# Attention's row sums added one block at a time into two accumulator halves, folded once per sweep; own tiles moved from 2, 5, 8, 11 to 3, 6, 9, 12

**Profiler page.** One profiled execution on the slowest core, in us unless ns is written; L12 is line 12 of the kernel. 1 busy time (PEld: TensorE's weight loads), 2 busy tenths in 40 slices (PEclk: granted clock), 3 DMA queues, 4 the chain that ended last, 5 costly groups with the idle time before them and its releaser, 6 DMA issues.

```text
span 2732.5 us, 54891 instructions; the slowest of 8 cores (2708.7 to 2732.5 us)
## 1 busy us (share of the span) xinstructions
PE 2546.5 (93%) x17846; PEld 1180.6 (43%) x17963; DVE 1895.4 (69%) x1689; ACT 1643.7 (60%) x1738; POOL 543.4 (20%) x462
## 2 busy tenths in 40 slices
PE   4888777799999999999999999999999999999999
PEld 1333333544444444444444444444455554444444
DVE  4666658669788889888889888885521257744981
ACT  3555458478888888888888888873211124421440
POOL 3545447100000000000000000002433223431440
PEclk8999999788999999999999999999999999999999
DMA  8777750712012030210203011021074344764654
GB/s 169 204 205 221 208 153 1 156 31 71 25 36 59 7 87 3 59 36 25 71 2 82 13 48 48 13 49 38 1 111 48 31 98 55 95 101 90 87 70 115
DMA packets 236861, 206.36 MB, mean 76 GB/s; under 512 B 110128, under 2 KB 191408, under 8 KB 236336
## 3 DMA queue, kind: packets, MB, share of 16 engines
q0 software_dynamic: 92368, 70.04, 19.0%
q1 hardware_dynamic: 144224, 132.80, 16.7%
HBM read 217.77 MB, written 46.66 MB: 97 GB/s over the span
## 4 chain that ended last, share of the span: by engine, by line
PE 75%; DVE 12%; issue 6%; ACT 2%; DMA 2%; POOL 2%; SPq 1%; DVEq 0%; ACTq 0%; POOLq 0%
PE psum L334 31%; PE psum L879 8%; DVE big L1447 7%; PE psum L883 6%; PE psum L881 6%; PE psum L900 6%; PE psum L909 6%; PE psum L1142 5%; DVE big L1438 3%; ACT big L1152 2%; POOL big L1878 1%; PE psum L918 1%; PE psum L919 1%; DMA big<-xkv 1%; PE psum L922 1%
## 5 line engine op out<-in xcount | busy, mean ns | idle before, releaser
L1152 ACT ACTIVATE big<-psum,big 128x1024 bf16<-128x1024 f32 (+3 forms) x1134 | 1202.8, 1111 | 409.2 <-PE psum L334 233.3
L334 PE MATMUL psum<-big 128*128 128x512 bf16 (+4 forms) x5687 | 1076.1, 344 | 123.3 <-DVE big L1525 44.3
L1447 DVE TENSOR_TENSOR big<-big 128x2048 f32<-128x2048 bf16 (+4 forms) x512 | 1108.1, 2170 | 60.7 <-ACT big L1152 12.2
L334 PEld LDWEIGHTS psum<-big 128*128 128x128 bf16 x5775 | 507.3, 98 | 678.6 <-issue 192.5
L1152 ACT ACTIVATE big<-psum 128x512 f32<-128x512 f32 (+4 forms) x371 | 279.0, 781 | 478.4 <-PE psum L334 431.0
L879 PE MATMUL psum<-big 64*128 64x512 bf16 x1024 | 391.6, 382 | 32.6 <-ACT big L1152 15.3
L880 PE MATMUL psum<-big 64*128 64x512 bf16 x1024 | 396.7, 387 | 0.0
L1438 DVE SCALAR_TENSOR_TENSOR big<-psum,big 128x1023 f32<-128x1023 f32 (+5 forms) x435 | 354.7, 842 | 59.6 <-ACT big L1152 31.8
L882 PE MATMUL psum<-big 64*128 64x512 bf16 x1024 | 392.5, 383 | 0.0
L884 PE MATMUL psum<-big 64*128 64x512 bf16 x1024 | 392.4, 383 | 0.0
L883 PE MATMUL psum<-big 64*128 64x512 bf16 x1024 | 391.7, 383 | 0.0
(11 more groups left out here) (94 smaller groups left out, 1812.3 us busy)
## 6 DMA issues: line engine op xcount, KB each, us to landing
big<-wup POOLq DMA_DIRECT2D x44, 512.0 KB, 6.1
big<-xkv POOLq DMA_DIRECT2D x16, 1024.0 KB, 11.8
kT_keep<-big SPq DMA_DIRECT2D x64, 256.0 KB, 5.1
v_keep<-big SPq DMA_DIRECT2D x64, 256.0 KB, 5.8
big<-kT_keep SPq DMA_DIRECT2D x64, 256.0 KB, 3.0
big<-kT_keep SPq DMA_DIRECT2D x128, 128.0 KB, 3.5
big<-v_keep SPq DMA_DIRECT2D x64, 256.0 KB, 4.0
big<-wdn POOLq DMA_DIRECT2D x16, 704.0 KB, 9.0
```

Source lines behind the costliest of these rows:

```text
L334: inst = e.matmul(out, lhsT=l, rhs=rh, start=(i == 0), stop=(i == len(pairs) - 1))
L1152: return e.activation(out=out, in_=in_, func=func, **kw)
L1447: return e.tensor_tensor(out=out, in0=in0, in1=in1, op=op)
```

**Starting point.**

| | us |
|---|---|
| median of 3 runs (lowest, highest) | 2723.94 (2718.63, 2885.02) |
| profiled execution, its own time | 2734.03 |
| its span (slowest core; cores 2708.7 to 2732.5) | 2732.5 |

**Reference program.**

```python
def mla_branch(c_q, c_kv, k_rope, ...):
    q = rms_norm((rms_norm(c_q, q_norm_g) @ w_uq).reshape(B, S, 8, 192), q_head_g)   # rotary on the last 64
    kv = (rms_norm(c_kv, kv_norm_g) @ w_ukv).reshape(B, S, 8, 256)
    k_nope, v = kv[..., :128], kv[..., 128:]
    k = rms_norm(concat([k_nope, k_pe]), k_head_g)                                   # rotary on the last 64
    s = einsum('bqhd,bkhd->bhqk', q_blk, k).astype(float32) * scale
    p = softmax(s, axis=-1).astype(v.dtype)
    return einsum('bhqk,bkhd->bqhd', p, v)

z = rms_norm(x, norm1_g) @ w_in            # split into u, v, c_q, c_kv, k_rope, gates
merged = gates[0] * gmlp_branch(u, v) + gates[1] * (mla_branch(...) @ w_b_o)
x = x + merged @ w_out
x = x + conv_gated_mlp(x)                  # 2816 channels, depthwise conv of width 3
```

**Modification.** Blocks are added singly: an even block into the first 1024 columns of the accumulator, an odd one into the second, each addition waiting for the one before the last instead of for the last. A new `fold` adds the two halves into a new tile `accF` after block 59 (63 in the last sweep). TensorE's `sums` reads `accF`, so it has one f32 product for each half of the queries instead of two, and the first two blocks of the next sweep wait for the fold instead of for `sums`. In the first stage the own tiles are 3, 6, 9, 12; their first two f32 pieces are issued between the stores of the tile before instead of behind them, and VectorE copies a block of keys ahead of each of its two normalisations instead of behind it.

```diff
--- before.py
+++ after.py
@@ -33,7 +33,7 @@
 NP4 = 2049
 NT = 16
 HALO = 16
-OWNT = (2, 5, 8, 11)
+OWNT = (3, 6, 9, 12)
 XORD = (*range(14), HALO, 14, 15)
 
 
@@ -217,6 +217,7 @@
     Pall = mem.alloc(NP * 1024, BF16, "B")
     Pb = [Pall[:, i * 1024:(i + 1) * 1024] for i in range(NP)]
     accS = mem.alloc(2048, F32, "B")
+    accF = mem.alloc(1024, F32, "B")
     rinv = mem.alloc(1024, F32, "B")
     Ot = mem.alloc(1024, F32, "B")
 
@@ -307,7 +308,7 @@
     q_mm, q_sq, q_ss, q_u, q_ln, q_rs, q_add, q_fin, q_rot = [sem("q_" + n) for n in ("mm", "sq", "ss", "u", "ln", "rs", "add", "fin", "rot")]
 
     d_halo = sem("d_halo")
-    p_oca = sem("p_oca")
+    p_oca, p_fold = sem("p_oca"), sem("p_fold")
     p_s, p_exp, p_pv, p_acc, p_sa, p_v1a, p_v1b, p_v2a = [sem("p_" + n) for n in ("s", "exp", "pv", "acc", "sa", "v1a", "v1b", "v2a")]
     p_oc, p_sum, p_ln, p_inv, p_o = [sem("p_" + n) for n in ("oc", "sum", "ln", "inv", "o")]
     e_qa, e_qab, e_s, e_sc, e_p, e_sum, e_ssum, e_inv = [sem("e_" + n) for n in ("qa", "qab", "s", "sc", "p", "sum", "ssum", "inv")]
@@ -353,7 +354,7 @@
     def added(n):
 
         b, kt = divmod(n, 64)
-        return 30 * b + kt // 2 + 1
+        return 60 * b + kt + 1
 
     TURN, USER = {}, []
     for _n in range(3):
@@ -552,6 +553,8 @@
                     own_load(m + 2)
                 if t - 1 in OWNT and j < 2:
                     keep(4 * OWNT.index(t - 1) + 2 + j)
+                if t + 1 in OWNT and j < 2:
+                    own_load(4 * OWNT.index(t + 1) + j)
                 if j == 1 and t + 2 < NT:
                     table_tile(t + 2)
                 if t >= 15:
@@ -564,10 +567,6 @@
                     e.wait_ge(a_rt, t)
                     cs = slice((t - 4) * 512, t * 512)
                     e.dma_start(out=RT[64:128, cs], in_=RT[0:64, cs]).then_inc(d_rt, 16)
-            if t + 1 in OWNT:
-                m = 4 * OWNT.index(t + 1)
-                own_load(m)
-                own_load(m + 1)
             if t == 13:
                 own_load(16)
                 own_load(17)
@@ -911,12 +910,11 @@
 
         def sums(b, half, bank):
             if half == 0:
-                e.wait_ge(p_acc, added(64 * b + (63 if b == BL else 59)))
+                e.wait_ge(p_fold, b + 1)
                 if b < BL:
                     e.wait_ge(p_exp, 64 * (b + 1))
             o = half * 512
-            e.matmul(PB[bank], lhsT=onesf, rhs=accS[:, o:o + 512], start=True, stop=False, skip_group_check=True)
-            inst = e.matmul(PB[bank], lhsT=onesf, rhs=accS[:, 1024 + o:1536 + o], start=False, stop=b == BL, skip_group_check=True)
+            inst = e.matmul(PB[bank], lhsT=onesf, rhs=accF[:, o:o + 512], start=True, stop=b == BL, skip_group_check=True)
             if b < BL:
                 for i in range(4):
                     inst = e.matmul(PB[bank], lhsT=ones, rhs=PX[i][:, o:o + 512], start=False, stop=i == 3, skip_group_check=True)
@@ -1581,13 +1579,13 @@
         for t in range(1, NT):
             n = 4 * t - 4
             k_rope_in(t)
+            k_copy(n)
             if t in OWNT:
                 x_norm(4 * OWNT.index(t))
-            k_copy(n)
+            rope_k(t)
+            k_copy(n + 1)
             if t in OWNT:
                 x_norm(4 * OWNT.index(t) + 1)
-            rope_k(t)
-            k_copy(n + 1)
             v_copy(n + 1)
             if t in OWNT:
                 q_keep(2 * OWNT.index(t))
@@ -1674,17 +1672,23 @@
         e.wait_ge(e_o, 1)
         e.tensor_copy(out=OT[:, :, 2048:2050], in_=PB[0][:, 64:80].rearrange("p (h t) -> p h t", h=H)).then_inc(e_done, 1)
 
-        def add_pair(n):
+        def add(n):
             b, kt = divmod(n, 64)
-            i = (60 * b + kt) % NP
-            e.wait_ge(p_exp, n + 2)
-            if kt == 0:
+            half = accS[:, kt % 2 * 1024:(kt % 2 + 1) * 1024]
+            e.wait_ge(p_exp, n + 1)
+            if kt < 2:
                 if b > 0:
-                    e.wait_ge(p_sum, b)
-                e.tensor_copy(out=accS, in_=Pall[:, i * 1024:(i + 2) * 1024]).then_inc(p_acc, 1)
+                    e.wait_ge(p_fold, b)
+                e.tensor_copy(out=half, in_=prob(n)).then_inc(p_acc, 1)
             else:
-                e.wait_ge(p_acc, added(n) - 1)
-                tt(accS, Pall[:, i * 1024:(i + 2) * 1024], accS, ALU.add).then_inc(p_acc, 1)
+                e.wait_ge(p_acc, added(n) - 2)
+                tt(half, prob(n), half, ALU.add).then_inc(p_acc, 1)
+
+        def fold(b):
+            e.wait_ge(p_acc, added(64 * b + (63 if b == BL else 59)))
+            if b > 0:
+                e.wait_ge(p_sum, b)
+            tt(accF, accS[:, 0:1024], accS[:, 1024:2048], ALU.add).then_inc(p_fold, 1)
 
         def take_b(b):
             e.wait_ge(p_v2a, 64 * (b + 1))
@@ -1702,11 +1706,14 @@
         for n in range(0, N_ALL, 2):
             b, kt = divmod(n, 64)
             if kt == 0 and b > 0:
+                fold(b - 1)
                 take_b(b - 1)
-            if not is_side(n):
-                add_pair(n)
+            for i in (n, n + 1):
+                if not is_side(i):
+                    add(i)
             if n - 6 in SUM_AT:
                 normalise(SUM_AT[n - 6])
+        fold(2 * H - 1)
         take_b(2 * H - 1)
 
         e.memset(mhalf, -0.5).then_inc(v_const, 1)
```

**Effect.** Faster: a run takes 5.0% less time than it did.

The changed kernel takes 2585.68 us (median of 4 runs, 2580.26 to 2586.21) against 2722.39 us for the kernel before (median of 4 runs, 2718.63 to 2885.02): ratio 0.9498, 95% interval 0.9478 to 0.9517. The slowest core of the profiled execution spans 2584.7 us.

A forecast was written before the change was run, and what follows sets the result against it. The prediction took VectorE to pace attention, and VectorE and ScalarE to stand level after the change. From 2724 us it took 55 for attention and 20 for the first stage: 2649 us, range 2605 to 2700 with 8 chances in 10.

The forecast's parts named there:

- VectorE paced attention: In attention before the change: VectorE sets the pace, 81.0 us a sweep, with ScalarE waiting 6.8 us a sweep for its additions.
- 1.15 us from start to start: VectorE's single additions in attention: estimated pitch 1.15 us, as they overlap like ScalarE's independent operations; 58 take 66.7 us.
- 76 us a sweep "with two engines level": Attention: VectorE and ScalarE both come to 74.2 us, so a sweep takes 76 us, saving 5 us each, 80 over 16.
- the old 3.1 us wait for the last value product: VectorE's sweep in attention: a 3.1 us wait counted beside the fold's 1.2 us in the 74.2 us sum.
- 74.2 us as ScalarE's floor: Attention: ScalarE's own minimum for a sweep, 81.0 less its 6.8 us wait for VectorE, as high as VectorE's sum.
- 2.1 us of f32 work a sweep: TensorE in attention: four recorded f32 passes fewer a sweep, 2.1 us, though TensorE is near its limit too.
- 25 us taken off for the clock: Start of attention: at the lower clock TensorE paces and some sweeps gain nothing, so 55 us counted instead of 80.
- 20 us in the first stage: First stage: earlier issue of own tiles' f32 pieces and a key copy ahead of normalisation remove most waits, 4 x 5 us.

**Why the prediction was wrong.**

The forecast was 2649 us, 75 us less; measured were 2585.68, 137 less. The direction was right, and so was the cause of the gain. Wrong were the engine that limits the kernel afterwards and the size of three terms.

**The main cause was named: VectorE paced attention, and the change took that away.** Before, a sweep lasted 81.2 us, with VectorE at work for all but 9 us of it and ScalarE stopping 6.8 us for its buffers. After, it lasts 73.4. With single additions in two halves but no fold a sweep takes 77.1 us: 4.1 gained. With the fold as well, so that VectorE no longer waits 5.57 us for TensorE's sums, but with TensorE's f32 product still made twice, it takes 75.1: 2.05 more. Without the second product it takes 73.4: the last 1.64. The fold alone, with the additions in pairs, gives 77.9. 16 x 7.8 = 125 us, and with the first stage left as it was and only attention changed the kernel took 2598.93 us, which is 124 of the 137 gained.

**Single additions are cheaper for their distance from their input, not for their size.** The prediction took 1.15 us from start to start for additions that do not wait for the one before them, by the overlap that ScalarE had shown on its own instructions. It is 1.136: a guess from another engine that came out close. With one number changed, so that each addition waits for the one just before it, the spacing is 1.322 us and the sweep 83.0, longer than the 81.2 before the change. So the splitting by itself is a loss of 5.1 us a sweep against pairs (83.0 - 77.9), and the second accumulator half that lets each wait for the one before the last turns it into a gain of 4.5 (77.9 - 73.4). The Trainium skill, on the page VectorE: DVE Perf Modes, section The DRAIN you can't avoid, reports that eight copies with a semaphore after each took as long as eight with one after the last, and adds that a next operation that is not held starts earlier. The Trainium skill's section Rules for kernel authors, on the same page, advises fewer operations, not fewer semaphores. Here a wait on the operation just before did cost time, 1.322 against 1.136 us from start to start, and the faster kernel has twice the additions.

**Failed step: 76 us a sweep "with two engines level".** The prediction added up 74.2 us of work and waits on VectorE, took 74.2 us as ScalarE's floor, and put 1.8 us on top because two engines stood level. The sweep is 73.4. In VectorE's sum the fold (1.2 us) and the old 3.1 us wait for the last value product stood side by side; in the trace the fold runs inside that wait, of which 1.3 us is left. ScalarE's 74.2 us was the sweep less its waits for VectorE alone, and held another 2.2 us a sweep of waits for others (122.7 - 92.2 us in 13.6 sweeps), so it was no floor. And the engine at the limit is neither of the two but TensorE: with its f32 product for the sums doubled, the sweep grew 1.64 us and VectorE's own wait grew as much (1.56 to 3.22). The prediction noted that TensorE loses 2.1 us of f32 work a sweep and gave it nothing; it is worth about 1.6, or 21 to 26 us in all. This step cost 45 us: 80 counted for 16 sweeps, 125 there.

**Failed step: 25 us taken off for the clock.** The prediction said that at the lower clock at the start of attention TensorE paces the kernel and some sweeps gain nothing. The page of the profile that it read was of core 2. Two rows of windows in the kernel before, from 560 to 640 us, core 2 and then core 4 (busy us of PE, PEld, DVE, ACT, POOL with counts, granted clock, DMA share, GB/s):

```profile
560.00:640.00 80.00, 79.91 (x575) 34.87 (x572) 58.54 (x28) 64.12 (x60) 0.00 (x0) 0.81 0.09 21
```
```profile
560.00:640.00 80.00, 77.73 (x647) 34.69 (x646) 68.04 (x33) 68.50 (x67) 0.00 (x0) 1.00 0.14 38
```

Core 2 had 0.81 of the full clock and 575 matmuls in the stretch; core 4 had 1.00 and 647. Only cores 2 and 3 of eight were at 0.81 there: it was a state of two cores in one execution, as the clock of every core would have told. In the changed kernel all eight cores had 1.00 from 560 to 1000 us, with TensorE busy 299.96 of 300 us on core 7 from 600 on: a fuller TensorE was not granted less.

The thought itself holds where the clock is low. The kernel with the change but for the place of the first stage's loads has the changed attention, and in one execution, on another chip, its cores 0 to 3 had 0.81. The same stretch there, core 0 and then core 7:

```profile
560.00:640.00 80.00, 80.00 (x588) 34.35 (x586) 64.23 (x58) 65.94 (x61) 0.00 (x0) 0.81 0.08 21
```
```profile
560.00:640.00 80.00, 79.96 (x720) 37.49 (x716) 76.24 (x70) 76.49 (x74) 0.00 (x0) 1.00 0.20 51
```

At 1.00 the change took the matmuls in these 80 us from 647 to 720, at 0.81 from 575 to 588: TensorE paces both kernels there. From the first score product to the second sweep's copy it is 178.0 us on core 2 of the kernel before and 176.3 on this core 0, and 160.6 and 147.8 on the two core 7. So the low clock took 11 us of the gain where it occurred, and it occurred in none of the changed kernel's four runs, whose cores had 0.982 to 0.987 in the mean.

**Over-sized: 20 us in the first stage.** There are about 14. The wait for the own tiles' f32 pieces (20.6 us on core 7's VectorE) did vanish, as forecast. But on that core the pieces now land in 13.1 us in place of 7.5, and stores of keys in 7.7 in place of 4.4; waits of 8.0 and 5.7 us for stores took the place of the old one, and VectorE's normalisations take 14 us more (below). On the other cores these losses are smaller. With the loads put back behind the stores the first scores start at 514.5 us, against 505.1 with the whole change and 518.8 with the old first stage, so the earlier loads are about 9 of the 14 us, by one execution of each kernel; the split between copy order and tile places stays open.

The terms as measured: 75 forecast + 45 (sweep) + 25 (clock) - 6 (first stage) = 139, against 137.

**What to carry to other kernels.**

When an accumulation on one engine paces a loop, look at the wait between its instructions before their count: two accumulators taken in turn, so that each waits for the one before the last, made twice as many half-size additions faster than half as many full-size ones. Look next at what the accumulator waits for before it may be reused; a small copy or fold frees it. Count work that the change puts into an old wait once, not beside the wait, and take a term that shortens a nearly full engine as worth something. And before a low clock enters a sum, look at the clock of every core: one core's page may show a state that the others don't have.

**What the runs showed of the hardware.**

A VectorE addition of 128x1024 (f32 and bf16 in, f32 out) lasts 1.224 us in the mean; starts are 1.136 us apart when each waits on the one before the last, and 1.322 when on the last. The wait on the direct predecessor costs 0.19 us.

VectorE and GpSimd instructions with two inputs in SBUF took longer here when they ran at the same time. In the kernel before, VectorE's four normalising instructions ran while GpSimd stood idle, and GpSimd's five products ran while VectorE mostly waited (timelines, VectorE then GpSimd, core 7):

```profile
210.34 2.83 DVE L1438 SCALAR_TENSOR_TENSOR big<-big 128x512 bf16<-128x512 f32 x4
```
```profile
201.36 5.03 POOL L1878 TENSOR_TENSOR big<-big 128x512 bf16<-128x512 f32 x5 [8.07 <-DVE big L1447]
```

With the loads early, the changed kernel runs them at the same time; VectorE's last two of the kind come when GpSimd is idle again:

```profile
221.37 5.20 DVE L1436 SCALAR_TENSOR_TENSOR big<-big 128x512 bf16<-128x512 f32 x4
229.17 1.41 DVE L1436 SCALAR_TENSOR_TENSOR big<-big 128x512 bf16<-128x512 f32 x2
```
```profile
219.65 6.37 POOL L1885 TENSOR_TENSOR big<-big 128x512 bf16<-128x512 f32 x5 [8.07 <-DVE big L1445]
```

Four instructions take 5.20 us in place of 2.83, and GpSimd's five 6.37 in place of 5.03. The last two take 1.41 us, 0.7 each as in the kernel before. The Trainium skill, page GPSIMD Engine Reference, section Specifications, has this as a shared SBUF interface with contention for VectorE instructions with two SBUF inputs; the rows agree. Taking a wait away had set the two engines on top of each other.

At 0.81 of the clock TensorE got through 588 matmuls in 80 us, at 1.00 through 720, in the same kernel and execution, busy all the time in both.
